# A hybrid decoder step on eight cores: transposes of the first tiles moved to DMA transfers, and the last step cut into halves and quarters

## The edit

For tile 4's queries and keys, the mixed halves of tiles 2 and 3, and the residuals of tiles 0 to 3, the TensorE transposes and ScalarE copies go; DMA transposes stand in the sync queue between the loads of the gate and ple weights instead, each group with a semaphore of its own. Around them, waits and positions of single operations are moved: GpSimd computes roots (`rstd2`) ahead of casts of gate weights, and three sample states (`q_state`) instead of seven are loaded ahead of the loop, the other four inside it. In the last step the transposes and copies of the mixed tile are done in halves (ScalarE copies one, VectorE the other), its output product begins with the half that comes first, and the second half of its residual is added in place by VectorE and cast by ScalarE. The diff, cut (context lines, counters that follow from the new semaphores, and some moves of single operations are left out):

```diff
--- before.py
+++ after.py
...
@@ -397,32 +392,32 @@
...
                 e.wait_ge(sem["x1"], p + 1)
-                e.dma_start_transpose(out=T[p].A, in_=flat(T[p].QK)).then_inc(sem["x1D"], 16)
+                e.dma_start_transpose(out=T[p].A, in_=flat(T[p].QK)).then_inc(sem["x1D%d" % p if p < 4 else "x1D"], 16)
...
                 e.wait_ge(sem["rot"], rot_n(p, "q") + 1)
-                e.dma_start_transpose(out=c.QK[:, 0:4, :], in_=c.QR).then_inc(sem["qkD"], 16)
+                e.dma_start_transpose(out=c.QK[:, 0:4, :], in_=c.QR).then_inc(sem["qkD4" if p == 4 else "qkD"], 16)
...
                 e.wait_ge(sem["rot"], rot_n(p, "k") + 1)
-                e.dma_start_transpose(out=c.QK[:, 4:8, :], in_=c.KR).then_inc(sem["qkD"], 16)
+                e.dma_start_transpose(out=c.QK[:, 4:8, :], in_=c.KR).then_inc(sem["qkD4" if p == 4 else "qkD"], 16)
...
                 e.wait_ge(sem["mixb"], p + 1)
-                e.dma_start_transpose(out=c.A[:, 4:8, :], in_=c.KRB).then_inc(sem["mixD"], 16)
+                e.dma_start_transpose(out=c.A[:, 4:8, :], in_=c.KRB).then_inc(sem["mixDE%d" % p if p < 4 else "mixD"], 16)
...
                 e.wait_ge(sem["mixa"], p + 1)
-                e.dma_start_transpose(out=c.A[:, 0:4, :], in_=c.VX).then_inc(sem["mixE"], 16)
+                e.dma_start_transpose(out=c.A[:, 0:4, :], in_=c.VX).then_inc(sem["mixDE%d" % p if p < 4 else "mixE"], 16)
...
@@ -466,20 +461,32 @@
...
                 piece(PI["out", k])
+            for k in range(3):
+                piece(PI["gate", k])
+            qD(4)
+            kD(4)
+            piece(PI["gate", 3])
+            mixD(2)
+            mixE(2)
+            e.wait_ge(sem["mixa"], 4)
+            for k in range(4, 6):
+                piece(PI["gate", k])
+            mixD(3)
+            mixE(3)
+            for k in range(6, 8):
+                piece(PI["gate", k])
+            x1D(0)
+            for k in range(2):
+                piece(PI["ple", k])
             load_p(0)
             load_p(1)
-            for k in range(4):
-                piece(PI["gate", k])
-            e.wait_ge(sem["mixa"], 4)
-            for k in range(4, 8):
-                piece(PI["gate", k])
-            for k in range(2):
-                piece(PI["ple", k])
+            x1D(1)
             load_xT(5)
...
             load_p(2)
+            x1D(2)
             load_p(3)
+            x1D(3)
             store_y(0)
...
@@ -650,7 +657,9 @@
...
                 c = T[p]
-                if 4 < p < LAST:
+                if p == 4:
+                    e.wait_ge(sem["qkD4"], 32)
+                elif 4 < p < LAST:
                     e.wait_ge(sem["qkD"], 32 * (p - 4))
...
@@ -739,7 +748,9 @@
...
                 c = T[p]
-                if n == 0:
+                if n == 0 and p in (2, 3):
+                    e.wait_ge(sem["mixDE%d" % p], 32)
+                elif n == 0:
                     e.wait_ge(sem["mixTa"], mix_n(p) + 1)
...
@@ -767,19 +778,13 @@
...
-            def x1tr(p):
-                c = T[p]
-                e.wait_ge(sem["x1"], p + 1)
-                for k in range(8):
-                    m = e.transpose(out=PTv[:, k, :], in_=c.QK[:, k, :], identity=identb[:])
-                m.then_inc(sem["x1tr"], 1)
...
                 c = T[p]
-                if 3 < p < LAST - 1:
+                if p < 4:
+                    e.wait_ge(sem["x1D%d" % p], 16)
+                else:
                     e.wait_ge(sem["x1D"], 16 * (p - 3))
-                else:
-                    e.wait_ge(sem["x1Ta"], x1_n(p) + 1)
                 for k in range(8):
...
@@ -871,46 +876,34 @@
...
             z(4, "su")
-            e.wait_ge(sem["mixa"], 2)
-            qktr(4, PTB[3])
             z(4, "rg")
-            e.wait_ge(sem["mixTa"], 2)
-            mixtr(2)
             e.wait_ge(sem["ot"], 4)
             out_half(0, G[0], 0)
-            e.wait_ge(sem["mixTa"], 3)
-            mixtr(3)
             out_half(0, G[1], 1)
-            e.wait_ge(sem["mixa"], 4)
-            scores(4, G[4])
+            e.wait_ge(sem["mixa"], 3)
             state(4)
...
             out_half(1, G[3], 1)
-            o(4, G[4])
+            e.wait_ge(sem["mixa"], 4)
+            scores(4, G[4])
             e.wait_ge(sem["bt"], 1)
...
             out_half(2, G[1], 1)
-            x1tr(0)
+            o(4, G[4])
             z(4, "sg")
...
             out_half(3, G[3], 1)
-            e.wait_ge(sem["x1Ta"], 1)
-            x1tr(1)
             e.wait_ge(sem["bt"], 3)
...
             e.wait_ge(sem["sga"], 5)
-            e.wait_ge(sem["x1Ta"], 2)
-            x1tr(2)
             ple(0, PAIR_Z)
...
             ple(1, PAIR_A)
-            e.wait_ge(sem["x1Ta"], 3)
-            x1tr(3)
             e.wait_ge(sem["yg"], 1)
...
@@ -983,52 +976,87 @@
...
             z(p, "rg")
-            sgu(p, G[2])
-            e.wait_ge(sem["th"], w + 1)
-            out_half(u, G[0], 0)
-            out_half(u, G[1], 1)
-            mixtr(p)
-            e.wait_ge(sem["S"], NCH)
-            e.wait_ge(sem["ot"], p + 1)
-            ple(u, PAIR_C)
-            e.wait_ge(sem["rga"], p + 1)
-            e.wait_ge(sem["sga"], p + 1)
-            out_half(p, Z[0], 0)
+            def out_part(i, bank, n, ks):
+                for k in ks:
+                    m = e.matmul(out=bank, lhsT=T[i].A[:, k, :], rhs=wout[:, k, n * 512:(n + 1) * 512], start=(k == 0), stop=(k == 7))
+                if ks[-1] == 7:
+                    m.then_inc(sem["out"], 1)
+            def mix_half(n):
+                src = T[p].KRB if n else T[p].VX
+                e.wait_ge(sem["mixb" if n else "mixa"], p + 1)
+                for h in range(4):
+                    m = e.transpose(out=XTv[1 - n][:, h, :], in_=src[:, h * 128:(h + 1) * 128], identity=identb[:])
+                m.then_inc(sem["mixtr"], 1)
+            def ple_half(i, bank, n):
+                e.wait_ge(sem["pT"], i + 1)
+                for k in range(2):
+                    m = e.matmul(out=bank, lhsT=T[i].PT[:, k, :], rhs=wple[:, k, n * 512:(n + 1) * 512], start=(k == 0), stop=(k == 1))
+                m.then_inc(sem["ple"], 1)
...
                 if i == LAST:
-                    e.wait_ge(sem["x1Ta"], 5 + n)
+                    e.wait_ge(sem["x1Ta"], 1 + n)
                 for k in range(4):
...
-                e.wait_ge(sem["x1Ta"], (5 if i == u else 7) + kh)
+                e.wait_ge(sem["x1Ta"], (1 if i == u else 3) + kh)
                 for k in range(4 * kh, 4 * kh + 4):
...
-            x1tr_half(u, 0)
-            out_half(p, Z[1], 1)
-            x1tr_half(u, 1)
+            e.wait_ge(sem["th"], w + 1)
+            e.wait_ge(sem["mixTa"], mix_n(u) + 1)
+            out_part(u, G[0], 0, range(0, 2))
+            sgu(p, G[2])
+            out_part(u, G[0], 0, range(2, 8))
+            out_part(u, G[1], 1, range(0, 8))
+            mix_half(1)
+            e.wait_ge(sem["S"], NCH)
+            e.wait_ge(sem["ot"], p + 1)
+            ple_half(u, G[3], 0)
+            mix_half(0)
+            ple_half(u, G[4], 1)
+            e.wait_ge(sem["rga"], p + 1)
+            e.wait_ge(sem["sga"], p + 1)
+            e.wait_ge(sem["mixTa"], 5)
+            for n in range(2):
+                for k in range(4, 8):
+                    e.matmul(out=Z[n], lhsT=T[p].A[:, k, :], rhs=wout[:, k, n * 512:(n + 1) * 512], start=(k == 4), stop=False)
+            e.wait_ge(sem["mixTd"], 1)
+            for n in range(2):
+                for k in range(4):
+                    m = e.matmul(out=Z[n], lhsT=T[p].A[:, k, :], rhs=wout[:, k, n * 512:(n + 1) * 512], start=False, stop=(k == 3))
+                m.then_inc(sem["out"], 1)
+                x1tr_half(u, n)
             gate_quarter(u, G[0], 0, 0)
...
             x1tr_half(p, 0)
+            e.wait_ge(sem["bt"], p + 2)
+            ple_half(p, Z[0], 0)
             e.wait_ge(sem["bt"], p + 3)
-            ple(p, PAIR_Z)
-            x1tr_half(p, 1)
+            ple_half(p, Z[1], 1)
             e.wait_ge(sem["th"], u + 1)
             gate_quarter(p, G[0], 0, 0)
-            gate_quarter(p, G[0], 0, 1)
+            x1tr_half(p, 1)
             e.wait_ge(sem["th"], u + 2)
             gate_quarter(p, G[1], 1, 0)
+            gate_quarter(p, G[0], 0, 1)
             gate_quarter(p, G[1], 1, 1)
...
@@ -1221,30 +1246,23 @@
...
             cast("out", 6)
-            mixTa(2)
             sua(4, zb(4, "su"))
             table(AF.Silu, 3)
-            qkTa(4, PTB[3])
-            mixTa(3)
+            cast("gate", 1)
             sq2(0, PAIR_A)
-            cast("gate", 1)
+            rga(4, zb(4, "rg"))
             cast("gate", 3)
             sq2(1, PAIR_B)
-            rga(4, zb(4, "rg"))
             cast("gate", 5)
             sq2(2, PAIR_A)
+            cast("gate", 7)
             sga(4, zb(4, "sg"))
-            x1Ta(0)
-            cast("gate", 7)
             sq2(3, PAIR_B)
             cast("ple", 0)
-            x1Ta(1)
             cast("ple", 1)
...
```

(63 more changed lines are left out.)

## The computation

```python
def hybrid_layer(x, p, s0, pos, ...):                 # x (B, L, 1024), p (B, L, 256)
    z = rms_norm(x, norm_pre) @ w_in                   # 3584 columns: su sv sg rq rk rv rg, 512 each
    a_out = silu(sg) * spatial_gating(gelu(su), gelu(sv), sgu_w, sgu_b, sgu_ln)
    q = rotary(rq, pos)
    k = rotary(rk, pos) * (RET_DK ** -0.5)
    o, s_final = retention(q, k, rv, s0)               # 4 heads of 128, chunks of 128
    o = group_norm(o) * ret_gn
    b_out = silu(rg) * o
    mix = concatenate([a_out, b_out], axis=-1) @ w_out
    x = x + rms_norm(mix, norm_post)
    x = x + sigmoid(x @ w_ple_gate) * (p @ w_ple_proj)
    return x, s_final, v_rows
```

## Baseline

| what | value |
|---|---|
| time, median of 3 runs | 403.07 us (402.68 to 403.57) |
| the profiled execution's own time | 406.03 us |
| its span on the slowest core (core 4) | 404.5 us |
| spans of the eight cores | 396.9 to 404.5 us |
| busy in the span: TensorE, VectorE, ScalarE, GpSimd | 385.4, 300.4, 230.0, 218.1 us |

### Its profile

One profiled execution on the slowest core, in us unless ns is written; L12 is line 12 of the kernel. 1 busy time (PEld: TensorE's weight loads), 2 busy tenths in 40 slices (PEclk: granted clock), 3 DMA queues, 4 the chain that ended last, 5 costly groups with the idle time before them and its releaser, 6 DMA issues.

```text
span 404.5 us, 8204 instructions; the slowest of 8 cores (396.9 to 404.5 us)
## 1 busy us (share of the span) xinstructions
PE 385.4 (95%) x2283; PEld 187.7 (46%) x2283; DVE 300.4 (74%) x653; ACT 230.0 (57%) x383; POOL 218.1 (54%) x314
## 2 busy tenths in 40 slices
PE   5699999999999999999999989999999999999994
PEld 4344555554544445444544434444444444455442
DVE  3658769958886776868685965878696969778756
ACT  4457559786735845465555634565564555663542
POOL 1346758995395284766655270735536272818410
PEclk9899999999999999999999998999999999999998
DMA  7999979998459873567695597878675774620202
GB/s 202 310 335 290 324 248 278 296 299 243 105 134 211 246 156 117 115 159 145 151 156 139 105 208 168 198 217 183 177 224 147 190 194 107 188 71 14 79 0 105
DMA packets 64795, 73.19 MB, mean 181 GB/s; under 512 B 37872, under 2 KB 44784, under 8 KB 64752
## 3 DMA queue, kind: packets, MB, share of 16 engines
q1 hardware_dynamic: 62448, 70.57, 63.8%
q0 software_dynamic: 2304, 2.10, 4.3%
HBM read 52.60 MB, written 13.63 MB: 164 GB/s over the span
## 4 chain that ended last, share of the span: by engine, by line
PE 74%; DMA 8%; DVE 7%; issue 4%; POOL 2%; ACT 2%; SPq 1%; POOLq 0%; DVEq 0%; ACTq 0%
PE ps_z L638 28%; PE ps_g L786 10%; PE ps_g L753 9%; PE ps_g L608 6%; PE ps_z L608 5%; PE ps_g L747 3%; DMA s_stage<-w_in 3%; PE ps_t L608 2%; PE ps_g L802 2%; DMA s_xt<-s_kr 1%; DVE s_ba L1491 1%; DMA s_xt<-s_qk 1%; DMA s_stage<-s_stage 1%; DMA s_pst<-pT 1%; PE ps_g L726 1%
## 5 line engine op out<-in xcount | busy, mean ns | idle before, releaser
L638 PE MATMUL ps_z<-s_win,s_xt 128*128 128x512 bf16 x672 | 153.1, 380 | 0.0
L638 PEld LDWEIGHTS ps_z<-s_win,s_xt 128*128 128x128 bf16 x672 | 64.0, 98 | 71.4
L786 PE MATMUL ps_g<-s_wgate,s_xt 128*128 128x512 bf16 x208 | 48.7, 380 | 0.7 <-DMA s_xt<-s_qk 0.7
L753 PE MATMUL ps_g<-s_wout,s_xt 128*128 128x512 bf16 x160 | 37.9, 392 | 2.0 <-DMA s_xt<-s_kr 2.0
L1767 POOL TENSOR_TENSOR s_stat<-s_stat 128x4 f32<-128x4 f32 x17 | 5.4, 319 | 63.2 <-DVE s_stat L1454 63.2
L1135 ACT ACT_TABLE_LOAD x27 | 34.6, 1283 | 0.5
L1160 ACT ACTIVATE s_ba<-ps_g 128x1024 f32<-128x1024 f32 x14 | 14.3, 1023 | 36.1 <-PE ps_g L786 36.1
L1753 POOL TENSOR_TENSOR s_vh<-s_vb,s_cf 128x512 bf16<-128x512 bf16 x15 | 23.5, 1569 | 12.6 <-ACT s_vb L1091 12.6
L786 PEld LDWEIGHTS ps_g<-s_wgate,s_xt 128*128 128x128 bf16 x208 | 19.6, 98 | 22.9 <-issue 1.2
L1501 DVE SCALAR_TENSOR_TENSOR s_ba<-s_ba,ps_g 128x1024 f32<-128x1024 f32 x15 | 18.3, 1220 | 15.6 <-ACT s_ba L1160 15.6
L1146 ACT ACTIVATE s_xt<-ps_g 128x1024 bf16<-128x1024 f32 x14 | 14.3, 1024 | 26.2 <-PE ps_g L753 23.3
(11 more groups left out here) (253 smaller groups left out, 763.9 us busy)
## 6 DMA issues: line engine op xcount, KB each, us to landing
s_x<-x SPq DMA_DIRECT2D x16, 512.0 KB, 5.2
yp<-s_x SPq DMA_DIRECT2D x14, 512.0 KB, 3.5
s_stage<-w_in SPq DMA_DIRECT2D x13, 512.0 KB, 12.9
s_xst<-xT SPq DMA_DIRECT2D x13, 512.0 KB, 5.9
s_ba<-w_in SPq DMA_DIRECT2D x6, 512.0 KB, 13.5
s_wgate<-w_in SPq DMA_DIRECT2D x6, 512.0 KB, 13.4
s_stage<-st SPq DMA_DIRECT2D x10, 256.0 KB, 5.0
ss_out<-s_stage SPq DMA_DIRECT2D x10, 256.0 KB, 4.7
```

The lines of the kernel that those rows point to most:

```text
L638: m = e.matmul(out=Z[n % 2], lhsT=T[p].A[:, k, :], rhs=win[:, k, nb * 512:(nb + 1) * 512], start=(k == 0), stop=(k == 7))
L753: m = e.matmul(out=bank, lhsT=T[p].A[:, k, :], rhs=wout[:, k, n * 512:(n + 1) * 512], start=(first and k == ks[0]), stop=(not first and k ...
L786: m = e.matmul(out=bank, lhsT=c.A[:, k, :], rhs=wgate[:, k, n * 512:(n + 1) * 512], start=(k == 0), stop=(k == 7))
```

## A guess before measuring

TensorE was taken to set the pace where the first tiles hand over to the loop. From 403.07 us, 1.6 us for the transposes and 1.2 us for the last step gave about 400.3 us, range 397.8 to 403.6.

## On the chip

New time over old: 0.9969, so close to no change.

| | time | ratio to before |
|---|---|---|
| before | 403.44 us (22 runs) | |
| after | 402.13 us (22 runs) | 0.9969, 95% interval 0.9954 to 0.9984 |

The change is worth 1.25 us, with an interval of 0.6 to 1.9 us; 2.8 us had been forecast. The time itself lies in the forecast range.

A forecast was written before the change was run, and what follows sets the result against it.

The forecast's parts named there:

- early single moves: Single operations moved early in the kernel, ahead of the moved transposes; counted as nothing.
- the transposes: Handover from first tiles to loop: seven groups off TensorE save 3.15 us, 1.5 us given back in waits, about -1.6 us.
- the last step: Last step: two engines copy halves, second output half ends about 1 us sooner, one VectorE addition goes; -1.2 us.
- crowded transfers: Ahead of gate 0: transfers crowd weight loads, gate 0 starts 2 to 3 us later, about 404.5 us; slower had 0.18.
- one addition less: Last step: VectorE runs without a gap into the last sums, and one 0.65 us addition leaves it.
- The state loads moved into the loop: Sample states loaded later, inside the loop; counted as nothing.

## Looking back

### Why the forecast had the right sign and less than half of its size came

**The main cause: reordered statistics between 55 and 70 us.** The forecast counted the early single moves, ahead of any moved transpose, as nothing. That was its wrong step. They are four moves that the diff, as it is cut, leaves out. On VectorE the group-norm statistics of tile 0 go behind the copy of its state, and those of tile 1 behind the state of tile 2; on ScalarE the copy of tile 3's queries and keys goes behind four value copies, and the third state copy behind two gates. With the four moves put back the kernel took 0.9932 of the time before (0.9910 to 0.9953), where the kernel after took 0.9969 (0.9954 to 0.9984); with those moves alone in the kernel before it took 1.0047 (1.0021 to 1.0072). So they cost 1.5 us or 1.9 us by the times, and 1.03 us or 1.37 us on TensorE's way from tile 0's scores to tile 5's first input product.

Without them the change gives 403 x 0.0068 = 2.7 us by the times (1.9 to 3.6 us), close to the 2.8 us forecast for the whole. That closeness is partly luck: on TensorE's ways both terms of the forecast came out smaller, 1.35 us and not 1.6 us for the transposes, 0.68 us and not 1.2 us for the last step, 2.0 us together.

The mechanism is a chain over three engines. Tile 0's group-norm statistics now run behind its state copy, and those of tile 1 behind the state of tile 2, which VectorE must wait for. GpSimd computes a root from each of these statistics, in order with its other work. First the kernel before, slowest core, with tile 0's scores at 51.33 us: VectorE's statistics of tiles 0 and 1, then GpSimd's two roots, each with what stands behind it.

```profile
56.91 0.90 DVE L1450 BATCH_NORM_STATS2 s_stat<-ps_g 128x6 f32<-128x128 f32 x4
...
61.78 0.89 DVE L1450 BATCH_NORM_STATS2 s_stat<-ps_g 128x6 f32<-128x128 f32 x4 [0.34 <-PE ps_g L680]
...
58.84 1.04 POOL L1769 TENSOR_TENSOR s_stat<-s_stat,s_mhalf 128x4 f32<-128x4 f32 x1
59.85 2.49 POOL L1753 TENSOR_TENSOR s_vh<-s_wgate,s_cf 128x512 bf16<-128x512 bf16 x2
...
63.70 1.01 POOL L1769 TENSOR_TENSOR s_stat<-s_stat,s_mhalf 128x4 f32<-128x4 f32 x1
64.66 1.04 POOL L1811 CAST s_win<-s_wgate 128x1024 bf16<-128x1024 f32 x1
```

VectorE of the kernel after, slowest core, with tile 0's scores at 51.53 us: the statistics of tile 0, the state of tile 2 with the wait ahead of it, the statistics of tile 1.

```profile
57.58 0.88 DVE L1471 BATCH_NORM_STATS2 s_stat<-ps_g 128x6 f32<-128x128 f32 x4
...
62.59 0.88 DVE L1462 SCALAR_TENSOR_TENSOR s_Sst<-s_Sst,ps_g 128x128 f32<-128x128 f32 x4 [1.67 <-PE ps_g L675]
63.38 0.89 DVE L1471 BATCH_NORM_STATS2 s_stat<-ps_g 128x6 f32<-128x128 f32 x4
```

GpSimd on the same core:

```profile
59.16 0.20 POOL L1793 TENSOR_TENSOR s_stat<-s_stat 128x4 f32<-128x4 f32 x1 [1.94 <-DVE s_stat L1475]
59.50 1.45 POOL L1795 TENSOR_TENSOR s_stat<-s_stat,s_mhalf 128x4 f32<-128x4 f32 x1
60.51 2.30 POOL L1779 TENSOR_TENSOR s_vh<-s_wgate,s_cf 128x512 bf16<-128x512 bf16 x2
64.96 0.19 POOL L1793 TENSOR_TENSOR s_stat<-s_stat 128x4 f32<-128x4 f32 x1 [2.15 <-DVE s_stat L1475]
65.30 1.01 POOL L1795 TENSOR_TENSOR s_stat<-s_stat,s_mhalf 128x4 f32<-128x4 f32 x1
66.26 1.04 POOL L1837 CAST s_win<-s_wgate 128x1024 bf16<-128x1024 f32 x1
```

Behind the first root stand the scaled values (L1779), for which TensorE's state product waits 0.67 us; behind the second stands a weight cast (L1837), for which TensorE waits 0.30 us. Counted from tile 0's scores they begin 0.5 us and 1.4 us later than before. TensorE waits another 0.35 us for the mask product of VectorE, which takes 2.12 us here and 1.35 us before (last section). The three waits are 1.32 us together. TensorE was busy all but 0.3 us of 45 to 70 us before, so each of these went straight into the time. That VectorE's order is to blame, and not ScalarE's, shows on the way from tile 0's scores to tile 4's first product: 22.13 us after, 20.44 us with only VectorE's two swaps put back, 22.48 us with only ScalarE's two moves put back, 21.20 us with both put back. Beside ScalarE's old order VectorE's swaps cost 1.28 us, about the three waits, and ScalarE's moves give 0.35 us back. The times of the two single runs, 0.9950 (0.9918 to 0.9982) and 0.9974 (0.9943 to 1.0005), don't part them.

**The moved transposes: size nearly right, wrong brake.** The forecast took 3.15 us of TensorE work away and gave back 1.5 us in waits, 1.6 us net. With the early moves put back, the way from tile 0's scores to tile 5's first input product is 66.91 us, 1.35 us less than the 68.26 us before. But the waits were laid to crowded transfers, with tile 0's residual or the last gate weights ending last. On no core of the kernel after does the profile put a wait of gate products 0 to 3 down to a transfer. The transfer of tile 0's residual took 5.4 to 7.6 us from its issue (5.11 us in the forecast) and landed 1.6 to 3.7 us ahead of gate product 0. Gate product 0 waited 1.1 to 1.9 us, on all eight cores, for VectorE's first product of tile 2's norm: it writes into the PSUM pair that this product reads. Before, that product ended at 102.75 us and the gate product began at 104.02 us. On core 5 of the kernel after the gate product follows the end of VectorE's by 0.36 us (104.26 to 104.62 us), so the slack was about 0.9 us, against 2.25 us of removed transposes (five groups of 0.45 us). And VectorE's path had grown: the scores and the normalised v of tile 4 were moved in between the residuals of tiles 0 and 1. VectorE's products of tiles 0 and 2, the kernel before (slowest core), then the kernel after (core 5):

```profile
92.97 1.28 DVE L1491 SCALAR_TENSOR_TENSOR s_ba<-ps_g,s_stat,s_gpost 128x1024 f32<-128x1024 f32 x1
...
101.50 1.25 DVE L1491 SCALAR_TENSOR_TENSOR s_ba<-ps_g,s_stat,s_gpost 128x1024 f32<-128x1024 f32 x1
...
91.97 1.28 DVE L1512 SCALAR_TENSOR_TENSOR s_ba<-ps_g,s_stat,s_gpost 128x1024 f32<-128x1024 f32 x1 [1.28 <-POOL s_stat L1814]
...
103.01 1.25 DVE L1512 SCALAR_TENSOR_TENSOR s_ba<-ps_g,s_stat,s_gpost 128x1024 f32<-128x1024 f32 x1
```

From one to the other it is 8.5 us before and 11.0 us after, and VectorE has no gap of note in the 11.0 us. Two runs tell VectorE's queue from the transfers: with the root of tile 2 taken out from behind the cast that waits for its transfer, gate product 0 came 31.00 us after tile 4's first product instead of 31.02; with the normalised v moved back behind tile 2's residual as well, it came after 28.98 us. Transfers are not far behind as a limit: in that last run one core waited 1.06 us for the residual's transfer. Most of the gain was lost again by tile 5's first input product, so the run gave 0.9954 (0.9931 to 0.9977), which is not clearly below 0.9969.

**The last step: right place, size too large.** 1.2 us were forecast; from the end of the last input product to the last store 0.68 us were gained (22.01 to 21.33 us in the median of the cores, which agree within 0.1 us). The halved copies did what was expected: the second output half of the last tile ends 10.20 us after the last input product before (390.11 - 379.91) and 9.04 us after (386.14 - 377.10). Then part of it is lost. The forecast took VectorE, without a gap before, as what sets the end, and one addition less as a gain. After the change the second residual half goes through VectorE and then through a ScalarE cast ahead of its transposes, and TensorE's gate quarters wait for that. Slowest core of the kernel after: cast, transposes, copy, first tanh, VectorE's product.

```profile
391.48 0.63 ACT L1331 ACTIVATE s_qk<-s_x 128x512 bf16<-128x512 f32 x1
...
392.36 0.38 PE L1008 MATMUL ps_g<-s_identb,s_qk 128*128 128x128 bf16 x4
...
392.84 0.60 ACT L1311 ACTIVATE s_xt<-ps_g 128x512 bf16<-128x512 bf16 x1 [0.73 <-PE ps_g L1008]
...
394.71 0.60 ACT L1316 ACTIVATE s_tmp<-ps_g 128x512 f32<-128x512 f32 x1 [1.26 <-PE ps_g L1015]
...
395.48 0.69 DVE L1746 SCALAR_TENSOR_TENSOR s_tmp<-s_tmp,ps_z 128x512 f32<-128x512 f32 x1 [1.16 <-ACT s_tmp L1316]
```

VectorE now idles 1.16 us for the tanh. That tanh begins 17.96 us after the last input product before and 17.61 us after: of 1.16 us, 0.35 us are left there. VectorE's product of that half is 0.50 us sooner (18.88 to 18.38 us), as its own queue held it up a little before. The second tanh follows 0.86 us after the first instead of 1.72 us, so the second product no longer waits for it and is 0.67 us sooner, and with it the last store. No run changed the last step alone; this part rests on the traces, where the way is 22.01 us in both kernels with the old last step and 21.33 us in all six with the new one.

**Sum.** By the ways of the traces: +1.03 us for the early moves, -1.35 us for the transposes, -0.68 us for the last step, together -1.0 us; measured -1.25 us with an interval of 0.6 to 1.9 us. The state loads moved into the loop and the rest of the loop are not resolved: the loop's way differs by up to 5 us between the cores of one execution.

### What to carry to other kernels

Where the bounding engine has no idle time, price every reordered operation, also those far from the named change: follow what stands behind it in each in-order queue until it reaches that engine. Before taking work off the bounding engine, list for the next big product every condition that releases it (operand, weights, and the PSUM bank it overwrites) with its time before; the gain ends at the second latest of them. A gain at one product counts only if it is still there some products later, so measure between marks on all cores.

### What was not expected of the hardware

Operations stretched where VectorE and GpSimd were both reading. The mask product on VectorE took 2.12 to 2.15 us on all cores of the five kernels with VectorE's new early order, and 1.33 to 1.36 us on all cores of the three with the old one. Core 3 of the kernel after, VectorE and then GpSimd:

```profile
70.66 2.12 DVE L1349 TENSOR_TENSOR s_wsTb<-s_ba,s_cf 128x1024 bf16<-128x1024 f32 x1
...
70.43 1.27 POOL L1807 TENSOR_TENSOR s_kr<-s_tmp 128x512 bf16<-128x512 f32 x1
71.65 1.18 POOL L1793 TENSOR_TENSOR s_stat<-s_stat 128x4 f32<-128x4 f32 x1
```

The same three operations in the kernel before, slowest core:

```profile
69.84 1.35 DVE L1328 TENSOR_TENSOR s_wsTb<-s_ba,s_cf 128x1024 bf16<-128x1024 f32 x1
...
68.83 1.27 POOL L1781 TENSOR_TENSOR s_kr<-s_tmp 128x512 bf16<-128x512 f32 x1
70.13 1.12 POOL L1767 TENSOR_TENSOR s_stat<-s_stat 128x4 f32<-128x4 f32 x1
```

The shift in time changed what ran side by side. In the kernel after the mask product begins 0.23 us behind a GpSimd product and takes 0.77 us longer; before, 0.26 us of that GpSimd product were left. The small GpSimd operation behind it, on four numbers for each partition, takes 0.19 to 0.36 us elsewhere; beside the mask product it takes 1.18 us after and 1.12 us before, and in both kernels it ends within 0.1 us of the mask product's end.

The Trainium skill, "GPSIMD Engine Reference", Specifications, states that GpSimd's SBUF interfaces are shared with VectorE, with contention when VectorE's instruction has two SBUF inputs. The trace agrees: the mask product reads two SBUF tensors and is longer where it begins just behind a GpSimd product.

TensorE waited 0.35 us for the mask product, from 72.78 us on. An estimate from these rows: with 1.35 us the product would have ended at about 72.0 us, early enough for TensorE not to wait, so this wait comes from the stretch.
